# The end of the FFN reordered, high and low activations laid side by side, and weights split two pieces ahead

### What does this kernel compute?

```python
D_MODEL, SEQ, DEPTH, D_FF, CONV_WIDTH = 1024, 256, 2, 2816, 3

def conv_gated_mlp(h, w_up, conv_w, w_down):
    S = h.shape[1]
    u = h @ w_up
    pad = CONV_WIDTH // 2
    up = jnp.pad(u, ((0, 0), (pad, pad), (0, 0)))
    u = sum(up[:, t:t + S] * conv_w[t] for t in range(CONV_WIDTH))
    gate, val = jnp.split(u, 2, axis=-1)
    return (jax.nn.gelu(gate, approximate=True) * val) @ w_down

def reference(x, ...):
    for l in range(DEPTH):
        h = rms_norm(x, attn_pre_norm[l])
        ...
        x = x + rms_norm(merged @ w_out[l], attn_post_norm[l])
        h = rms_norm(x, ffn_pre_norm[l])
        x = x + rms_norm(conv_gated_mlp(h, w_up[l], ffn_conv[l], w_down[l]), ffn_post_norm[l])
    return x
```

### What does the change do?

Four things are changed. `split_at` gives piece n+2 in every step, also behind the first down piece. `hT` has the high and the low part of each of its eight chunks next to each other, so that the 512 columns of the wide matmul are contiguous. Up piece 21, the last, goes by the 256-column passes and without the reduce, and in its step VectorE makes gate product 9 ahead of the scaling and `g_lo` 9 ahead of the split. The last down piece starts on `g_hi` alone for the first token tile (`last_rows`): eight matmuls come before its wait for `g_lo`.

```diff
--- before.py
+++ after.py
@@ -284,14 +284,19 @@
 
 
 BESIDE = 6
-DOWN0 = PIECES.index(("down", 0, 0, 2, 1024))
+LAST_UP = 2 * NU - 1
+
+
+def beside(c):
+
+    return BESIDE <= c < LAST_UP
+
+
 
 
 def split_at(n):
 
-    if n < DOWN0:
-        return [n + 2]
-    return [m for m in ([n + 2, n + 3] if n == DOWN0 else [n + 3]) if m < NPIECE]
+    return [n + 2] if n + 2 < NPIECE else []
 
 
 def lambda_init(layer):
@@ -309,8 +314,8 @@
 
         sb("pad_512", [P, 96])
         x = sb("x_rows", [P, NT, D])
-        hT = sb("hT", [P, 2, KD, SEQ], F32R)
-        hT_hi, hT_lo = hT[:, 0], hT[:, 1]
+        hT = sb("hT", [P, KD, 2, SEQ], F32R)
+        hT_hi, hT_lo = hT[:, :, 0, :], hT[:, :, 1, :]
         raw = sb("w_raw", [P, RING, 2048])
         w_hi = sb("w_hi", [P, RING, 2048], F32R)
         w_lo = sb("w_lo", [P, RING, 2048], F32R)
@@ -961,6 +966,8 @@
                                 post_square(l, 0, t, 0)
                         if kind == "up":
                             u, b = c // 2, c % 2
+                            if c == LAST_UP:
+                                gated_hi(l, u - 1)
                             act.wait_ge(up_scaled_done, l * 2 * NU + (c + 1))
                             if b == 1 and u >= 2:
 
@@ -974,7 +981,7 @@
 
                                 act.wait_ge(conv_done, BASE + l * 2 * NU + c)
                                 nc.scalar.activation(conv[:, u % 2, 0, :], conv[:, u % 2, 0, :], ACT.Gelu_apprx_tanh).then_inc(gelu_done, 1)
-                                if u:
+                                if u and c != LAST_UP:
                                     gated_hi(l, u - 1)
                         elif kind == "down" and c == NU - 1 - LAG:
                             gated_hi(l, NU - 1)
@@ -1122,7 +1129,7 @@
                     scale_rows(l)
                     for j in range(2):
                         last = V.tensor_tensor(up_scaled[:, c % 2, j, :], up_half(c, j), token_scale, ALU.mult)
-                elif c < BESIDE:
+                elif not beside(c):
                     last = V.tensor_tensor(up_scaled[:, c % 2, :, :], bank[4 + c % 4][:].rearrange("p (j q) -> p j q", j=2),
                                            token_scale.rearrange("p (o q) -> p o q", o=1).broadcast_to([P, 2, SEQ]), ALU.mult)
                 else:
@@ -1377,16 +1384,18 @@
                         elif kind == "up":
                             u, b = c // 2, c % 2
 
+                            if c == LAST_UP:
+                                gated(l, u - 1)
                             scale_up(l, n, c)
-                            if b == 1 and u >= 1:
+                            if c == LAST_UP:
+                                gated_lo(l, u - 1)
+                            elif b == 1 and u >= 1:
                                 gated(l, u - 1)
                             if splits and c:
                                 for m in split_at(n):
                                     split_lo(l, m)
                             if b == 0 and u >= 2:
                                 gated_lo(l, u - 2)
-                            if c == 2 * NU - 1:
-                                gated_lo(l, NU - 2)
                             dve.wait_ge(conv_mid, l * 2 * NU + (c + 1))
                             dve.drain()
                             cv, src = conv[:, u % 2, b, :], up_scaled[:, c % 2, :, :].rearrange("p j q -> p (j q)")
@@ -1450,10 +1459,10 @@
             def passes_beside(dst, w_parts, k):
 
                 if k == 0:
-                    PE.matmul(dst, w_parts[0], hT[:, :, k, :], start=True, stop=False)
+                    PE.matmul(dst, w_parts[0], hT[:, k, :, :], start=True, stop=False)
                 last = PE.matmul(dst[:, 0:SEQ], w_parts[1], hT_hi[:, k, :], start=False, stop=False)
                 if k:
-                    last = PE.matmul(dst, w_parts[0], hT[:, :, k, :], start=False, stop=k == KD - 1)
+                    last = PE.matmul(dst, w_parts[0], hT[:, k, :, :], start=False, stop=k == KD - 1)
                 return last
 
             def rows(hi, lo, k, t):
@@ -1516,6 +1525,22 @@
                     last = PE.matmul(bank[3][:, t * P:(t + 1) * P], root_rows[:, t, :], ident[:], start=True, stop=True)
                 last.then_inc(scales_full, 1)
 
+            def last_rows(l, n):
+
+                f = NTILE - 4
+                hi, lo = cut(w_hi, n), cut(w_lo, n)
+                for h in range(2):
+                    for k in range(2):
+                        g = lhs_of("down", NU - 1, k, 0)
+                        PE.matmul(bank[(f + h) % NB][:], g[0], hi[:, k, h * 512:h * 512 + 512], start=False, stop=False)
+                        PE.matmul(bank[(f + h) % NB][:], g[0], lo[:, k, h * 512:h * 512 + 512], start=False, stop=False)
+                pe.wait_ge(g_lo_done, (l + 1) * NU)
+                for h in range(2):
+                    for k in range(2):
+                        g = lhs_of("down", NU - 1, k, 0)
+                        last = PE.matmul(bank[(f + h) % NB][:], g[1], hi[:, k, h * 512:h * 512 + 512], start=False, stop=k == 1)
+                    last.then_inc(tile_full, 1)
+
             def use_piece(l, n):
                 if n < 2:
                     if l == 0:
@@ -1538,7 +1563,7 @@
                     if c == BESIDE + 1:
                         pe.wait_ge(up_scaled_done, l * 2 * NU + (c - 1))
                     if c > BESIDE + 1:
-                        pe.wait_ge(up_summed, l * (2 * NU - BESIDE) + (c - 1 - BESIDE))
+                        pe.wait_ge(up_summed, l * (LAST_UP - BESIDE) + (c - 1 - BESIDE))
                     order = [(k, j) for k in range(8) for j in range(2)] if c == 0 else [(k, j) for j in range(2) for k in range(8)]
                     for k, j in order:
                         if c == 0 and j == 0 and k % 2 == 0:
@@ -1547,7 +1572,7 @@
                         if c == 1 and (k, j) == (0, 1):
                             turn_roots(l)
                         w_parts = (hi[:, k, j * P:(j + 1) * P], lo[:, k, j * P:(j + 1) * P])
-                        if c < BESIDE:
+                        if not beside(c):
                             last = passes(up_half(c, j), w_parts, hT_hi[:, k, :], hT_lo[:, k, :], k == 0, k == 7)
                         else:
                             last = passes_beside(up_banks(c)[:, j, :], w_parts, k)
@@ -1557,7 +1582,10 @@
                 width = cols // halves
                 if kind == "down":
                     f = NTILE - 4
-                    pe.wait_ge(g_lo_done, l * NU + (c + 1))
+                    if c < NU - 1:
+                        pe.wait_ge(g_lo_done, l * NU + (c + 1))
+                    else:
+                        pe.wait_ge(g_hi_done, l * NU + (c + 1))
                     start, stop = c == 0, c == NU - 1
                 else:
                     f = first_of(n)
@@ -1579,6 +1607,10 @@
                                 pe.wait_ge(tile_emptied_dve, BASE + l * N_DVE + count)
                         else:
                             pe.wait_ge(tile_emptied_dve, BASE + l * N_DVE + 0)
+                    if kind == "down" and c == NU - 1 and t == 0:
+                        if h == 0:
+                            last_rows(l, n)
+                        continue
                     for part in parts:
                         hi, lo = cut(w_hi, part), cut(w_lo, part)
                         p_k0, p_nk = PIECES[part][2:4]
```

### What did one profiled run look like?

How to read it: one execution, slowest core, us unless ns; L and a number is a source line. 1 busy time by engine, 2 the same in 40 slices (tenths; PEclk the granted TensorE clock), 3 DMA queues, 4 the chain that set the end, 5 groups by cost and what they waited for, 6 DMA issues and landing times.

```text
span 1029.5 us, 14975 instructions
## 1 busy us (share of the span) xinstructions
PE 1012.4 (98%) x5732; PEld 882.2 (86%) x5732; DVE 720.4 (70%) x964; ACT 589.8 (57%) x859; POOL 132.7 (13%) x257
## 2 busy tenths in 40 slices
PE   8999999999999999999999999999999999999996
PEld 8889999888888988888788899998888889888885
DVE  5635566655586899999875355666555869999996
ACT  5657666565445655545475666665653457555543
POOL 3353114000002000000025321230000020000000
PEclk9999999999999999999999999999999999999999
DMA  8555445454444656465455544464345644656541
GB/s 257 179 176 154 123 143 167 159 165 164 144 159 148 205 205 204 164 204 169 141 163 172 167 131 124 147 210 164 123 138 169 205 143 166 232 176 205 164 164 42
DMA packets 109035, 170.74 MB, mean 166 GB/s; under 512 B 3377, under 2 KB 72804, under 8 KB 108964
## 3 DMA queue, kind: packets, MB, share of 16 engines
q1 hardware_dynamic: 107676, 166.88, 50.0%
q10 hardware_dynamic: 1208, 2.63, 0.7%
q0 software_dynamic: 80, 0.26, 0.1%
HBM read 168.72 MB, written 1.05 MB: 165 GB/s over the span
## 4 chain that ended last, share of the span: by engine, by line
PE 93%; DVE 3%; DVEq 1%; ACT 1%; issue 1%; POOL 0%; POOLq 0%; ACTq 0%
PE bank L1446 20%; PE bank L1448 19%; PE bank L1447 19%; PE high_banks L1456 10%; PE high_banks L1454 5%; PE high_banks L1829 2%; PE high_banks L1446 2%; PE high_banks L1447 2%; PE high_banks L1448 2%; PE high_banks L1453 1%; PE high_banks L1730 1%; PE high_banks L1751 1%; DVE w_lo L1073 1%; PE high_banks L1822 1%; PE high_banks L1739 1%; PE high_banks L1767 1%
## 5 line engine op out<-in xcount | busy, mean ns | idle before, releaser
L1073 DVE TENSOR_TENSOR w_lo<-w_raw,w_hi 128x2048 fp32r<-128x2048 f32 (+3 forms) x174 | 364.3, 2095 | 162.9 <-ACT w_hi L719 162.6
L719 ACT ACTIVATE w_hi<-w_raw 128x2048 fp32r<-128x2048 f32 (+3 forms) x174 | 305.0, 1754 | 141.8 <-PE high_banks L1456 97.8
L1446 PE MATMUL bank<-w_hi,hT 128*128 128x512 f32 (+2 forms) x700 | 258.5, 369 | 1.5 <-DVE hT L1152 0.8
L1448 PE MATMUL bank<-w_hi,hT 128*128 128x512 f32 (+2 forms) x700 | 252.9, 361 | 0.0
L1447 PE MATMUL bank<-w_lo,hT 128*128 128x512 f32 (+2 forms) x700 | 252.5, 361 | 0.0
L1456 PE MATMUL high_banks<-hT,w_hi 128*128 128x512 f32 x448 | 159.7, 396 | 0.0
L1446 PEld LDWEIGHTS bank<-w_hi,hT 128*128 128x128 f32 x700 | 131.5, 188 | 17.8 <-issue 3.0
L1448 PEld LDWEIGHTS bank<-w_hi,hT 128*128 128x128 f32 x700 | 131.4, 188 | 14.1
L1447 PEld LDWEIGHTS bank<-w_lo,hT 128*128 128x128 f32 x700 | 131.7, 188 | 13.0
L1454 PE MATMUL high_banks<-hT,w_lo 128*128 128x256 f32 x512 | 132.3, 279 | 0.0
L1454 PEld LDWEIGHTS high_banks<-hT,w_lo 128*128 128x128 f32 x512 | 96.5, 188 | 5.5
(11 more groups left out here) (238 smaller groups left out, 1484.3 us busy)
## 6 DMA issues: line engine op xcount, KB each, us to landing
w_raw<-in_w_up_dram SPq DMA_DIRECT2D x44, 1024.0 KB, 5.0
w_raw<-in_w_in_dram SPq DMA_DIRECT2D x36, 1024.0 KB, 5.1
w_raw<-in_w_in_dram SPq DMA_DIRECT2D x36, 768.0 KB, 4.3
w_raw<-in_w_down_dram SPq DMA_DIRECT2D x22, 1024.0 KB, 4.8
w_raw<-in_w_out_dram SPq DMA_DIRECT2D x8, 1024.0 KB, 4.9
w_raw<-in_w_in_dram SPq DMA_DIRECT2D x8, 672.0 KB, 4.1
w_raw<-in_w_branch_mla_dram SPq DMA_DIRECT2D x4, 1024.0 KB, 4.9
w_raw<-in_w_branch_diff_dram SPq DMA_DIRECT2D x4, 1024.0 KB, 4.8
```

The costliest lines, as they stand in the source:

```text
L719: nc.scalar.activation(w_hi[:, n % RING, 0:nk * cols], raw[:, n % RING, 0:nk * cols], ACT.Copy).then_inc(hi_done, 1)
L1073: V.tensor_tensor(w_lo[:, n % RING, s], raw[:, n % RING, s], w_hi[:, n % RING, s].bitcast(F32), ALU.subtract).then_inc(lo_done, 1)
L1446: PE.matmul(dst, lhs[1], rhs_hi, start=start, stop=False)
L1448: return PE.matmul(dst, lhs[0], rhs_hi, start=False, stop=stop)
```

### How long did it take before?

| | before |
|---|---|
| median of three runs | 1029.8 us (1029.79 to 1030.1) |
| profiled execution: its time, its span | 1031.32 us, 1029.5 us |
| PE busy | 1012.4 us, 98% of the span, 5732 matmuls |
| DVE busy | 720.4 us, 70% |
| ACT busy | 589.8 us, 57% |
| granted TensorE clock | 0.997 |
| chain that ended last | PE 93%, DVE 3% |
| splits on DVE (L1073) | 174, 364.3 us busy, mean 2095 ns |

### What was expected?

The prediction took TensorE to bound the kernel, with VectorE nearly as full. It summed 1029.8 + 15.4 - 1.0 + 0.3 = 1044.5 us, 8 times in 10 between 1040.5 and 1047 us.

### What happened to the run time?

Slower: a run takes 1.3% more time than it did.

The changed kernel took 1043.88 us (1043.69 to 1044.26, 4 runs) beside 1029.87 us for the kernel before: +14.0 us, a ratio of 1.0131 with a 95% interval of 1.0116 to 1.0145. It is slower.

A forecast was written before the change was run, and what follows sets the result against it.

The forecast's parts named there:

- fourteen waits at up pieces: TensorE waits 1.1 us for VectorE's split in rounds u = 3 to 9, seven in each of two layers: +15.4 us.
- an earlier start of down 9: At the layer's end, reordering lets down 9 start at 1011.1, not 1011.60: -0.5 us per layer, -1.0 in all.
- the last down piece: Down 10 didn't wait before, so its new order gains nothing and delays the first tile's squares: +0.3 us.
- VectorE's order sets this: In up 19's step, unchanged work ahead of up 20's split keeps it at 991.42 to 993.70; TensorE wants it at 992.74.
- The delay isn't made up later: In each FFN round, the 1.1 us delay stays, since the next round starts from TensorE's end of its first up piece.
- the adding up of this chain: From 1005.67: some 3.0 us through `g_lo` 9, then down 9's 2.28 us split, ending at 1010.95; down 9 starts at 1011.1.
- the new limit: At down 9, the split of down 9 comes after `g_lo` 9 and ends last, at 1010.95, before down 9 starts.
- The layout gave nothing: At the wide matmuls, the adjacent layout of `hT` counts as 0, because matmul starts stay column-bound.

### Why was the prediction right, and which terms were off?

The prediction was 1044.5 us, made up of fourteen waits at up pieces (+15.4 us), an earlier start of down 9 (-1.0 us) and the last down piece (+0.3 us). The changed kernel took 1043.88 us. The main term held in its mechanism and its size; one small term was too small, and at the last down piece two things that the prediction left out cancel.

**The main cause is that the low part of every second up piece now comes too late.** VectorE now splits up 20, for example, in the step of up 19, where it did so in the step of up 18 before. In the changed kernel TensorE waits fourteen times, 12.4 us in all by the profile, at the first matmul of an up piece for VectorE's split; the kernel before has no such wait. With the two-ahead splits alone the kernel took 1047.41 us against 1030.08 us, with the same fourteen waits; with everything of the change but these splits it took 1027.14 us. So the splits cost more than the whole loss of 14.0 us, and the rest of the change gives a part back.

**That VectorE's order sets this, and not the distance as such, held.** The prediction read it from the trace before: the round on VectorE starts when TensorE has finished the first up piece, and reduce, scaling, a split, `g_lo`, the taps, again reduce and scaling, and the gate product stand ahead of the split that TensorE needs next. Together they end 11.9 us into the round, and TensorE wants the result at 11.0 us. With the reduces taken out and the distance kept at two, that end comes at 9.3 us, the waits are gone and the kernel takes 1029.41 us. The Trainium skill (Perfetto Trace Analysis, Tensor Engine Instruction) calls the queues of VectorE and ScalarE strict FIFO; the trace agrees, in that every split stands in its program place.

**The size of it was right: 15.4 us were reckoned, as 14 waits of 1.1 us, and 15.2 us measured.** From the reduce of up 6 to that of up 20 the seven rounds grew from 374.46 to 491.76, 117.3 us, to 374.45 to 499.56, 125.1 us, in layer 0; and from 881.21 to 998.53, 117.3 us, to 886.77 to 1011.52, 124.75 us, in layer 1. That is 7.8 + 7.4 = 15.2 us. The waits come to 12.4 us only, since the profile counts 0.9 us for a wait by which TensorE's matmuls start 1.1 us later. Layer 0 has 0.4 us more because VectorE stood still for 0.43 us at 470.18, between two taps, for nothing that the profile shows; why is open. The delay isn't made up later, as the prediction said: VectorE only waits longer for TensorE at the start of the next round, 1.84 us for 0.72 us.

**The gain at the end was undersized.** The reordered gate product and `g_lo` 9 with the shorter scaling were to bring down 9 forward by 0.5 us per layer. It starts 12.3 us after the reduce of up 20 in layer 1 (1011.52 to 1023.80) where it started 13.1 us after it (998.53 to 1011.60), and in layer 0 12.3 us (499.56 to 511.85) instead of 13.0 (491.76 to 504.80): 0.8 us per layer, 1.5 us in all and not 1.0. The end of the chain in layer 1 (timeline):

```profile
1021.47 2.27 DVE L1080 TENSOR_TENSOR w_lo<-w_raw,w_hi 128x2048 fp32r<-128x2048 f32 x1
1023.80 0.50 PE L1455 MATMUL bank<-w_hi,g_lo 128*128 128x512 f32 x1 [1.11 <-DVE w_lo L1080]
```

The step that was off is the adding up of this chain: 3.0 us to the end of `g_lo` 9, 2.28 us for the split and 0.15 us to the first matmul, 5.43 us. It took 5.20 us, from the gate product at 1018.60 to 1023.80. `g_lo` 9 ended 2.95 us into it, at 1021.55; the split overlapped it by 0.08 us; and TensorE began 0.06 us behind the split and not 0.15. The chain also began 0.06 us sooner behind the reduce of up 20. The prediction had the new limit right: it is down 9's own split, for which TensorE waits 1.1 us in each layer. Where that split is made a piece earlier, down 9 doesn't wait at all, and the kernel with the three other parts took 1027.14 us, 2.9 us less than the kernel before.

**At the last down piece the number came out, but partly by luck.** The prediction said that down 10 didn't wait before, so that starting it on `g_hi` alone gains nothing and costs 0.3 us. It overlooked that the two-ahead splits put the split of down 10 ahead of `g_lo` 10 on VectorE, which makes `g_lo` 10 late (timeline of both engines in the changed kernel):

```profile
1028.75 1.07 DVE L1150 TENSOR_TENSOR g_lo<-conv_out,g_hi 128x512 fp32r<-128x512 f32 x1
1029.37 0.39 PE L1535 MATMUL bank<-w_hi,g_hi 128*128 128x512 f32 x1
1031.19 1.07 PE L1541 MATMUL bank<-w_hi,g_lo 128*128 128x512 f32 x4
```

`g_lo` 10 is ready at 1029.82, and TensorE is at down 10 at 1029.37. With the old order it would have waited there, an estimated 0.5 us per layer: with the two-ahead splits alone on the kernel before it lost 0.5 us at this place in layer 0. The eight matmuls on `g_hi` hide this wait. The sum left out both the wait and what hides it. What is left is the cost: from down 9's first matmul to the last result layer 1 went from 1011.60 to 1024.73, 13.13 us, to 1023.80 to 1037.10, 13.30 us, +0.17 us. From down 9 in layer 0 to the first reduce of layer 1 it went from 504.80 to 881.21, 376.41 us, to 511.85 to 886.77, 374.92 us, which is +0.1 us if the 1.6 us of the clock (below) are taken off the former. Together that is the +0.3 us reckoned. No run changes this piece alone, so how much of it the later squares of the first tile cost isn't shown.

**The layout gave nothing, as the prediction said.** Alone, on the kernel before, it made a ratio of 1.0002 (0.9993 to 1.0011), with the same 0.354 us from one pair of matmuls to the next.

The terms as measured are 15.2 - 1.5 + 0.3 = 14.0 us, and 14.0 us is the difference of the medians. The two profiled spans differ by 12.4 us only, because the execution profiled before lost 1.6 us to something that the sum doesn't hold: TensorE's clock fell after its wait at down 9 in layer 0 (below). That execution took 1031.32 us, its kernel's median is 1029.87 us.

### What carries over to other kernels?

Where an engine prepares data for another in program order, the distance in pieces says little: add up what stands ahead of each preparation from the moment that the consumer releases that chain, and compare it with the consumer's time to the same point. Here, with one piece less of lead, the chain ended 1 us too late in every round, on an engine that the page shows 70% busy, and that idles more than before in each round. The same sum has to be made for whatever the moved work now stands ahead of, as `g_lo` 10 behind the split of down 10. A reorder at the end of a layer should be judged without the part that hurts: three parts of this change together were worth 2.9 us.

### What was unexpected in the hardware?

The fall of TensorE's clock after a short wait. In the kernel before both layers have the same wait of 1.9 us for `g_lo` at down 9. In the profiled execution the clock then fell in layer 0 and not in layer 1 (timeline of TensorE, then busy time of the engines in two stretches, with the granted clock after POOL):

```profile
504.80 0.57 PE L1446 MATMUL bank<-w_hi,g_lo 128*128 128x512 f32 x1 [1.93 <-DVE g_lo L1143]
505.18 0.63 PE L1447 MATMUL bank<-w_lo,g_hi 128*128 128x512 f32 x1
505.60 0.63 PE L1448 MATMUL bank<-w_hi,g_hi 128*128 128x512 f32 x1
...
508.52 0.39 PE L1446 MATMUL bank<-w_hi,g_lo 128*128 128x512 f32 x1
508.76 0.40 PE L1447 MATMUL bank<-w_lo,g_hi 128*128 128x512 f32 x1
```

```profile
504.80:508.50 3.70, 3.70 (x9) 2.91 (x10) 2.40 (x5) 1.10 (x2) 0.00 (x0) 0.54 0.63 186
1011.60:1015.00 3.40, 3.40 (x15) 2.84 (x16) 2.39 (x5) 0.81 (x1) 0.00 (x0) 1.00 0.00 0
```

Between 504.80 and 508.50 the granted clock is 0.54, near the lower of its two levels, 1.2 GHz, and 512-column matmuls start 0.427 us apart; behind that it is 1.00 again, 2.4 GHz, and they start 0.227 us apart in the long run. The Trainium skill (TensorE: Matmul & The Clock Gate, Back-to-back issue gap) gives N / 1.2 ns for the lower level, 427 ns for 512 columns; the trace agrees. It cost 3.72 us for nine starts instead of the 2.13 us of the first nine starts of down 9 in layer 1, some 1.6 us. That would fit the spread of the runs of the kernel before, from 1029.5 to 1032.2 us, but only one of them has a trace. With the layout alone the clock fell in layer 0 too, after 1.92 us of waiting, and with the two-ahead splits alone in layer 1, after 1.97 us. So it followed three of the six waits of 1.9 to 2.0 us at down 9 in these profiles. In the profiles of the changed kernel, of the one with its three other parts and of the one without reduces, where TensorE's waits in the FFN are at most 1.2 us, the granted clock stayed at full in the FFN up to the last matmul. That the wait at down 9 brings it on is what these profiles suggest; no run changed the length of this wait alone, and why it comes in one layer and not in the other is open.

Also, three 256-column passes cost hardly more than a 512 and a 256-column matmul, though they load a third set of weights: with the reduces taken out of the changed kernel a round of two such up pieces and a down piece took 16.98 us against 16.75 us, 0.12 us more for a piece of 16 such groups.
